# Two experts gathered in one pass of 256 one-hot columns, and the last chunk's transpose moved between the halves of a down product

## The chip, the cores and the metric

One Trainium2 chip, one of its cores. The metric is the device time of one execution in microseconds; the kernel before takes 1893.07 us (median of 3 runs, 1890.76 to 1894.17).

## What is computed

Two layers of a diffusion backbone over 256 latent and 256 context tokens, D_MODEL = 1024. The change touches only the last part, the expert layer of the latents:

```python
logits = (h @ router_w + router_b).astype(jnp.float32)
top_val, top_idx = lax.top_k(logits, TOP_K)
gates = jax.nn.softmax(top_val, axis=-1)
...
for e in range(N_EXPERTS):
    out = out + combine[..., e:e + 1] * swiglu(h, wg[e], wu[e], wd[e])
```

There are 8 experts, TOP_K = 2, swiglu(h) = (silu(h @ wg) * (h @ wu)) @ wd, and each expert is 3584 wide. All data are float32.

## The kernel before, in words

The engines run instruction streams written out by hand and meet through counting semaphores. Every float32 product is made of three: a matrix is split into a float32r part ("hi") and the rest ("lo"), and hi*hi, hi*lo and lo*hi are summed. Weights come in blocks of 128 x 2048 float32 (1 MB). SyncE loads them into six `raw` slots; ScalarE copies a block to `whi` (its function `split`, L1105 to L1110), VectorE makes `wlo` by subtraction (L1451 to L1455) and frees the raw slot. `whi` and `wlo` have three slots (SPLIT), so ScalarE may start on block n only when TensorE is through with block n - 3.

**Experts in rounds.** After the router (L1858 to L1884) VectorE knows each token's place in each expert's list, up to 128 places a round. A round (`round_of`) serves one expert: its tokens are picked out by a product with a one-hot matrix `hot` (two token tiles of 128 x 128, L1886 to L1890), and that is the gather (L983 to L992): for each of the 8 k-tiles of the hidden state four matmuls (hi and lo of two token tiles) into one 128 x 128 piece of PSUM. It comes in two parts of 16 matmuls, each filling one bank. ScalarE copies a part to `ghi`, VectorE makes `glo`. A round then takes 42 blocks (ROUND_BLOCKS): 7 chunks of 512 expert columns, each with gate (2 blocks), up (2 blocks) and down (2 blocks), 12 matmuls of 512 columns a block, so 504 in all (L1022 to L1024 for gate and up, L1052 to L1054 for down). `gate_block` and `down_block` (L108 to L115) give the order of blocks: the down product of chunk c - 1 stands behind gate and up of chunk c.

Between gate and down of a chunk: ScalarE takes silu (L1422), VectorE multiplies with up (`am`, L1959), TensorE transposes `am` in four pieces (`turn`, L1036 to L1041), ScalarE copies these to `athi` (`chunk_hi`), VectorE makes `atlo` (`chunk_lo`, L1947 to L1950), and the down product reads both. `athi` and `atlo` have one buffer.

**Small work spread over the round.** ps[7] serves all of it: scattering the result of the round before (`scatter`, 16 matmuls of 256 columns behind chunks 0 to 3, L994 to L1001) with an addition into `macc` (L1941 to L1944), the transpose of the one-hots behind chunk 4 (L1075 to L1083), then the gather for the next round. Its first half stands behind up of chunk 6, at block 38 of the order; its second half stands behind the last `turn` and ahead of the last down product (L1084 to L1087). `misc` counts TensorE's uses of ps[7], `misc_free` the readings of it.

**Loops.** Each engine runs the 8 rounds as a loop over one round's code, then a loop of 3 more passes, each under a condition, for experts with more than 128 tokens ("crowded"); with this case's inputs none of the three runs. ScalarE issues a Silu on one element at the head of each round (L1412), which loads its table.

```python
turn(NCH - 1)
spare(6)
gather(1, r + 2)
down(NCH - 1)
...
with pe.Fori(0, NEXP) as r:
    round_of(r)
```

Of the kernel before, what the change touches and what calls it, by code (L numbers as in the profile page):

```python
# [28 lines left out]
P = 128  # L29
# [14 lines left out]
NTAB = NEXP + OVER + 1  # L44
# [98 lines left out]
def build(nc, a, out):  # L143
    ctx = ExitStack()
    with ctx:
# [301 lines left out]
        def oin_tile(n):  # L447

            return ps[n] if n < 4 else ps[(0, 1, 7)[(n - 4) % 3]][:, 0:L]

# [54 lines left out]
        def _(pe):  # L505
# [498 lines left out]
            gather(0, 1)  # L1004
            gather(1, 1, bank=0)

            def round_of(r):
# [8 lines left out]
                def chunk_in(c, first, bank):  # L1016
                    for h in range(2):
                        j = block_wait(first + h)
                        for kk in range(4):
                            k = 4 * h + kk  # L1020
                            w = rhs(j, kk * CHUNK)
                            mm(ps[bank][:], ghi[:, k], w[0], start=(k == 0), stop=False)  # L1022
                            mm(ps[bank][:], ghi[:, k], w[1], start=False, stop=False)  # L1023
                            m = mm(ps[bank][:], glo[:, k], w[0], start=False, stop=(k == KT - 1))  # L1024
                        m.then_inc(used, 1)

                def gate(c):
                    if c == 0:
                        pe.wait_ge(misc_free, 7 * r + 2)
                    pe.wait_ge(e_a, NCH * r + (max(c - 1, 0) + 1))  # L1030
                    chunk_in(c, gate_block(c), c % 2)
# [11 lines left out]
                def down(c):  # L1043
                    pe.wait_ge(e_lo, NCH * r + (c + 2))
                    if c == 0:
                        pe.wait_ge(e_y, r + 1)
                    for h in range(2):
                        j = block_wait(down_block(c) + h)
                        for i in range(4):
                            f, n = 2 * h + i // 2, i % 2  # L1050
                            w = rhs(j, (i // 2) * D + n * CHUNK)
                            mm(ps[4 + n][:], athi[:, f], w[0], start=(c == 0 and f == 0), stop=False)  # L1052
                            mm(ps[4 + n][:], athi[:, f], w[1], start=False, stop=False)  # L1053
                            m = mm(ps[4 + n][:], atlo[:, f], w[0], start=False, stop=(c == NCH - 1 and f == 3))  # L1054
                        m.then_inc(used, 1)

                def spare(i):
                    pe.wait_ge(misc_free, 2 + 7 * r + i)

                for c in range(NCH):  # L1060
                    gate(c)
                    if c:
                        turn(c - 1)
                    up(c)
                    if c == NCH - 1:
                        spare(5)
                        gather(0, r + 2)
                    if c:
                        down(c - 1)
                    if c == 0:  # L1070
                        pe.wait_ge(e_y, r + 1)
                    if c < 4:
                        spare(c)
                        scatter(c)
                    if c == 4:  # L1075

                        spare(4)
                        for t in range(2):
                            nc.tensor.transpose(ps[7][:, t * P:(t + 1) * P], hot[:, t].bitcast(F32), ident[:])
                        for t in range(2):  # L1080
                            m = mm(ps[7][:, 256:257], hot[:, t].bitcast(F32), cw[:, t:t + 1],
                                   start=(t == 0), stop=(t == 1))
# [18 lines left out]
        def _(act):  # L1101
# [288 lines left out]
            def split_gathered(h, count, bank=7):  # L1390
                act.wait_ge(misc, count)
                copy(ghi[:, 4 * h:4 * h + 4, :], ps[bank][:].rearrange("p (k c) -> p k c", k=4)).then_inc(g_hi, 1)

            split_gathered(0, 1)
            split_gathered(1, 2, bank=0)
# [10 lines left out]
            def round_of(r):  # L1406
                def chunk_hi(c):
                    act.wait_ge(e_t, NCH * r + c + 1)
                    copy(athi[:], ps[6][:].rearrange("p (k c) -> p k c", k=4)).then_inc(e_hi, 1)
# [3 lines left out]
                for x in range(1, ROUND_BLOCKS):  # L1413
                    if x == 3:
                        act.wait_ge(used, r * ROUND_BLOCKS + O_MOE)
                        act.wait_ge(misc_free, 7 * r + 2)
                        result_hi()
                    for c in range(NCH):
                        if x == gate_block(c) + 4:
                            act.wait_ge(used, r * ROUND_BLOCKS + (O_MOE + gate_block(c) + 2))  # L1420
                            act.wait_ge(e_a, NCH * r + (c + 1))
                            nc.scalar.activation(sg[:], ps[c % 2][:], ACT.Silu).then_inc(e_silu, 1)  # L1422
                        if c < NCH - 1 and x == down_block(c):
                            chunk_hi(c)
                    if x == 30:
                        act.wait_ge(misc, 7 * r + 7)
# [9 lines left out]
            with act.Fori(0, NEXP) as r:  # L1436
                round_of(r)
            crowded = act.value_load(infoi[0:1, 0:1], min_val=0, max_val=OVER)
            with act.Fori(NEXP, NEXP + OVER) as r:
                with act.If(r < crowded + NEXP):  # L1440
                    round_of(r)
# [5 lines left out]
        def _(dve):  # L1447
# [438 lines left out]
            def one_hot(turn):  # L1886
                vv.tensor_copy(cw[:].unsqueeze(2), ctab[:, :, bass.ds(turn, 1)])
                for t in range(2):
                    m = vv.tensor_scalar(hot[:, t], iota[:], ptab[:, t, bass.ds(turn, 1)], None, ALU.is_equal)
# [3 lines left out]
            one_hot(0)  # L1893
# [24 lines left out]
            own.step(vv.memset(ptab[:, :, NTAB - 1:NTAB], -1.0))  # L1918
            own.step(vv.memset(ctab[:, :, NTAB - 1:NTAB], 0.0))
# [3 lines left out]
            def gathered_lo(h, count, bank=7):  # L1923
                dve.wait_ge(g_hi, count)
                k = slice(4 * h, 4 * h + 4)
                vv.tensor_tensor(glo[:, k, :], ps[bank][:].rearrange("p (k c) -> p k c", k=4), ghi[:, k, :].bitcast(F32),  # L1926
                                 ALU.subtract).then_inc(misc_free, 1)

            gathered_lo(0, 1)
            gathered_lo(1, 2, bank=0)  # L1930
# [15 lines left out]
            def round_of(r):  # L1946
                def chunk_lo(c):  # L1947
                    dve.wait_ge(e_hi, NCH * r + c + 1)
                    vv.tensor_tensor(atlo[:], ps[6][:].rearrange("p (k c) -> p k c", k=4), athi[:].bitcast(F32),
                                     ALU.subtract).then_inc(e_lo, 1)  # L1950

                for x in range(1, ROUND_BLOCKS):
                    if x == 3:
                        result_lo_part(2 * r + 2)
                    for c in range(NCH):
# [4 lines left out]
                        if c < NCH - 1 and x == down_block(c):  # L1960
                            chunk_lo(c)
                    if x in (6, 12, 18, 24):
                        q = x // 6 - 1
                        add_scattered(q, 7 * r + (3 + q))
# [6 lines left out]
                chunk_lo(NCH - 1)  # L1971
                split(J_MOE + ROUND_BLOCKS, O_MOE + ROUND_BLOCKS, r, ROUND_BLOCKS)
                gathered_lo(1, 2 * r + 4)

            with dve.Fori(0, NEXP) as r:
                round_of(r)
            crowded = dve.value_load(infoi[0:1, 0:1], min_val=0, max_val=OVER)
            with dve.Fori(NEXP, NEXP + OVER) as r:
                with dve.If(r < crowded + NEXP):
                    round_of(r)  # L1980
            result_lo_part(crowded * 2 + (2 * NEXP + 2))
            for q in range(4):
                add_scattered(q, crowded * 7 + (7 * NEXP + 3 + q), bank=q)
                dve.wait_ge(misc_free, crowded * 7 + (7 * NEXP + 3 + q))
# [211 lines left out]
```

## Time and profile before

| | |
|---|---|
| median of 3 runs | 1893.07 us |
| profiled execution, its own time | 1890.93 us |
| its span, first to last instruction | 1889.0 us |
| part ahead of the first expert matmul | 858.91 us |
| one round, start to start | 126.8 us |
| behind the last round | about 13 us |
| TensorE busy | 97% of the span |

PE is TensorE's matmuls and PEld its weight loads, DVE is VectorE, ACT is ScalarE, SP is SyncE. A line of a timeline reads: start in us, duration, engine, line, operation, what it writes and reads, count. The matmuls overlap, so the distance between two starts tells what one costs; the duration is longer.

### The profile page before, as it was taken

How to read it: one execution, taken by the hardware profiler on the slowest of the kernel's cores; microseconds unless marked ns; L12 is line 12 of the kernel's file. 1: busy time of each engine (PE TensorE's matmuls, PEld its weight loads, DVE VectorE, ACT ScalarE, POOL GpSimd, SP SyncE). 2: the span in 40 equal slices, each digit the busy share in tenths (PEclk: the TensorE clock that was granted, in tenths of full speed). 3: DMA queues.
4: the chain of work that ended last, by engine and by line, in shares of the span. 5: the costliest groups of instructions: out<-in, count | busy, mean ns of one | idle time of the engine just before them, and what ended most of it. 6: DMA issues, size and time to landing. Idle time of an engine off the chain costs nothing.

```text
span 1889.0 us, 23199 instructions
## 1 busy us (share of the span) xinstructions
PE 1826.8 (97%) x8928; PEld 1465.4 (78%) x8928; DVE 1325.6 (70%) x1268; ACT 996.3 (53%) x887; POOL 69.3 (4%) x65
## 2 busy tenths in 40 slices
PE   7999899999999999879999999999999999999997
PEld 2677787888888778577888888888888888888886
DVE  3654834544544557548889888888888888888887
ACT  2422323312222243536777777677777777777774
POOL 2100311000000020020000000000000000000000
PEclk9999999999999999888999999999999999999999
DMA  9454256322222363526989889989989999889894
GB/s 360 170 189 156 92 195 226 112 89 99 81 92 109 112 237 134 223 74 247 357 334 360 346 340 355 353 340 348 349 344 349 337 354 356 337 350 351 339 354 153
DMA packets 68567, 477.09 MB, mean 253 GB/s; under 512 B 7531, under 2 KB 9036, under 8 KB 11548
## 3 DMA queue, kind: packets, MB, share of 16 engines
q1 hardware_dynamic: 66176, 469.79, 65.5%
q0 software_dynamic: 1264, 4.20, 0.7%
q10 hardware_dynamic: 1068, 2.29, 0.4%
q8 instruction: 40, 0.66, 0.1%
q14 instruction: 19, 0.16, 0.0%
HBM read 475.20 MB, written 1.05 MB: 252 GB/s over the span
## 4 chain that ended last, share of the span: by engine, by line
PE 93%; DVE 2%; DMA 2%; POOL 1%; ACT 1%; issue 1%; SPq 0%; DVEq 0%; POOLq 0%; ACTq 0%
PE ps L1022 11%; PE ps L1024 11%; PE ps L1023 11%; PE ps L517 11%; PE ps L519 10%; PE ps L518 10%; PE ps L1052 6%; PE ps L1054 6%; PE ps L1053 6%; PE ps L535 2%; PE ps L990 2%; PE ps L1040 1%; DMA raw<-w_ada 1%; POOL ssum L2002 1%; PE ps L574 1%
## 5 line engine op out<-in xcount | busy, mean ns | idle before, releaser
L1454 DVE TENSOR_TENSOR wlo<-raw,whi 128x2048 fp32r<-128x2048 f32 x397 | 903.3, 2289 | 185.0 <-ACT whi L1103 184.0
L1103 ACT ACTIVATE whi<-raw 128x2048 fp32r<-128x2048 f32 x397 | 755.1, 1917 | 221.7 <-PE ps L1024 98.9
L1022 PE MATMUL ps<-whi,ghi 128*128 128x512 f32 x896 | 359.3, 401 | 1.6 <-DVE glo L1926 1.6
L1024 PE MATMUL ps<-whi,glo 128*128 128x512 f32 x896 | 354.3, 395 | 0.0
L1023 PE MATMUL ps<-wlo,ghi 128*128 128x512 f32 x896 | 354.0, 395 | 0.0
L517 PE MATMUL ps<-hhi,whi 128*128 128x512 f32 (+1 forms) x784 | 289.1, 369 | 4.9 <-DVE hlo L1531 3.3
L519 PE MATMUL ps<-hhi,wlo 128*128 128x512 f32 (+1 forms) x784 | 285.8, 365 | 0.0
L518 PE MATMUL ps<-hlo,whi 128*128 128x512 f32 (+1 forms) x784 | 285.8, 364 | 0.0
L1024 PEld LDWEIGHTS ps<-whi,glo 128*128 128x128 f32 x896 | 169.2, 189 | 39.7
L1022 PEld LDWEIGHTS ps<-whi,ghi 128*128 128x128 f32 x896 | 169.4, 189 | 38.1 <-issue 1.8
L1023 PEld LDWEIGHTS ps<-wlo,ghi 128*128 128x128 f32 x896 | 169.4, 189 | 35.6
L517 PEld LDWEIGHTS ps<-hhi,whi 128*128 128x128 f32 x784 | 148.7, 190 | 42.1 <-issue 19.0
L1052 PE MATMUL ps<-whi,athi 128*128 128x512 f32 x448 | 180.3, 402 | 0.0
L1054 PE MATMUL ps<-whi,atlo 128*128 128x512 f32 x448 | 176.7, 394 | 0.0
L1053 PE MATMUL ps<-wlo,athi 128*128 128x512 f32 x448 | 176.7, 394 | 0.0
L519 PEld LDWEIGHTS ps<-hhi,wlo 128*128 128x128 f32 x784 | 148.5, 189 | 23.8
L518 PEld LDWEIGHTS ps<-hlo,whi 128*128 128x128 f32 x784 | 148.7, 190 | 23.0
L1678 DVE SCALAR_TENSOR_TENSOR res<-ps,emod,res 128x256 f32<-128x256 f32 x176 | 77.1, 480 | 78.2 <-PE ps L519 78.2
L1103 ACT ACTIVATE ahi<-sil 128x512 fp32r<-128x512 f32 x22 | 13.5, 633 | 189.4 <-DVE sil L1687 189.4
L1052 PEld LDWEIGHTS ps<-whi,athi 128*128 128x128 f32 x448 | 84.2, 188 | 27.2 <-issue 8.9
L1054 PEld LDWEIGHTS ps<-whi,atlo 128*128 128x128 f32 x448 | 84.3, 188 | 20.0
L1053 PEld LDWEIGHTS ps<-wlo,athi 128*128 128x128 f32 x448 | 84.4, 188 | 17.5
(278 smaller groups left out, 1694.7 us busy)
## 6 DMA issues: line engine op xcount, KB each, us to landing
raw<-w_moe SPq DMA_DIRECT2D x337, 1024.0 KB, 5.5
raw<-w_ffn SPq DMA_DIRECT2D x33, 1024.0 KB, 5.0
raw<-w_ada SPq DMA_DIRECT2D x24, 1024.0 KB, 5.9
raw<-w_oda SPq DMA_DIRECT2D x24, 1024.0 KB, 5.9
raw<-w_in SPq DMA_DIRECT2D x10, 1024.0 KB, 7.2
raw<-w_oin SPq DMA_DIRECT2D x9, 1024.0 KB, 6.3
raw<-w_out SPq DMA_DIRECT2D x4, 1024.0 KB, 4.8
raw<-w_oout SPq DMA_DIRECT2D x4, 1024.0 KB, 4.8
```

The lines of the kernel that those rows point to most:

```text
L517: mm(dst, w[0], x[0], start=start, stop=False)
L518: mm(dst, w[0], x[1], start=False, stop=False)
L519: return mm(dst, w[1], x[0], start=False, stop=stop)
L1022: mm(ps[bank][:], ghi[:, k], w[0], start=(k == 0), stop=False)
L1023: mm(ps[bank][:], ghi[:, k], w[1], start=False, stop=False)
L1024: m = mm(ps[bank][:], glo[:, k], w[0], start=False, stop=(k == KT - 1))
L1052: mm(ps[4 + n][:], athi[:, f], w[0], start=(c == 0 and f == 0), stop=False)
L1053: mm(ps[4 + n][:], athi[:, f], w[1], start=False, stop=False)
L1054: m = mm(ps[4 + n][:], atlo[:, f], w[0], start=False, stop=(c == NCH - 1 and f == 3))
L1103: return nc.scalar.activation(dst, src, ACT.Copy, scale=scale)
L1454: vv.tensor_tensor(wlo[:, at % SPLIT], raw[:, slot], whi[:, at % SPLIT].bitcast(F32), ALU.subtract).then_inc(raw_free[slot], 1)
L1678: m = vv.scalar_tensor_tensor(out=res[:, d, at], in0=ps[4 + d % 3][:, at], scalar=emod[:, 40 + d, h:h + 1], in1=res[:, d, at], op0=ALU.mul ...
```

## The change

Four things. (1) The one-hots of two consecutive rounds stand side by side, 256 columns, and one gather serves both: four parts of 8 matmuls, two parts in each round (behind up of chunks 5 and 6). The gathered tokens live in `hhi` and `hlo`, idle by then, two pairs in turn. One-hots are made three rounds ahead, at block 9. (2) `athi` and `atlo` get two buffers. (3) The last `turn` moves between the two halves of the down product of chunk 5, and ScalarE's and VectorE's part of it to block 41; nothing stands ahead of the last down product. (4) The loop over rounds now has 2 passes with 4 rounds written out in each, and the crowded rounds are three nested conditions. SyncE's loops stay as they are.

```diff
-NTAB = NEXP + OVER + 1
+NTAB = NEXP + OVER + 3
+TURNS = 4
...
-        cw = sb("cw", [P, 2])
-        hot = sb("hot", [P, 2, P], F32R)
+        cw = sb("cw", [P, TURNS, 2])
+        hot = sb("hot", [P, 2, 2, 2 * P], F32R)
...
-        ghi = sb("ghi", [P, KT, P], F32R)
-        glo = sb("glo", [P, KT, P], F32R)
...
-        athi = sb("athi", [P, 4, P], F32R)
-        atlo = sb("atlo", [P, 4, P], F32R)
+        athi = sb("athi", [P, 2, 4, P], F32R)
+        atlo = sb("atlo", [P, 2, 4, P], F32R)
...
+        def gathered(tile, k, turn):
+
+            at = turn // 2 % 2 * 2 * P + turn % 2 * P
+            return tile[:, k, at:at + P]
+
+        def piece(tile, n, pair):
+
+            return tile[:, 2 * n:2 * n + 2, pair % 2 * 2 * P:pair % 2 * 2 * P + 2 * P]
+
+        def one_hots(t, turn):
+
+            return hot[:, turn // 2 % 2, t, turn % 2 * P:turn % 2 * P + P]
...
-            def gather(h, made, bank=7):
+            def gather(n, pair, made, bank=7):
...
-                for kk in range(4):
-                    k = 4 * h + kk
+                for kk in range(2):
+                    k = 2 * n + kk
...
-                        m = mm(ps[bank][:, kk * P:(kk + 1) * P], src[:, i // 2, k * P:(k + 1) * P], hot[:, i // 2],
-                               start=(i == 0), stop=(i == 3))
+                        m = mm(ps[bank][:, kk * 2 * P:(kk + 1) * 2 * P], src[:, i // 2, k * P:(k + 1) * P],
+                               hot[:, pair % 2, i // 2], start=(i == 0), stop=(i == 3))
...
-            gather(0, 1)
-            gather(1, 1, bank=0)
-
-            def round_of(r):
+            for n in range(4):
+                gather(n, 0, 2, bank=(7, 0, 1, 2)[n])
+
+            def round_of(r, s):
...
                 for c in range(NCH):
                     gate(c)
                     if c:
                         turn(c - 1)
                     up(c)
-                    if c == NCH - 1:
-                        spare(5)
-                        gather(0, r + 2)
+                    if c >= 5:
+                        spare(c)
+                        gather(2 * (s % 2) + c - 5, s // 2 + 1, r + 4)
                     if c:
-                        down(c - 1)
+                        down(c - 1, 0)
+                        if c == NCH - 1:
+                            turn(c)
+                        down(c - 1, 1)
...
-                turn(NCH - 1)
-                spare(6)
-                gather(1, r + 2)
-                down(NCH - 1)
-
-            with pe.Fori(0, NEXP) as r:
-                round_of(r)
+                down(NCH - 1, 0)
+                down(NCH - 1, 1)
+
+            with pe.Fori(0, NEXP // TURNS) as q:
+                for s in range(TURNS):
+                    round_of(q * TURNS + s, s)
             crowded = pe.value_load(infoi[0:1, 0:1], min_val=0, max_val=OVER)
-            with pe.Fori(NEXP, NEXP + OVER) as r:
-                with pe.If(r < crowded + NEXP):
-                    round_of(r)
+            with pe.If(crowded > 0):
+                round_of(NEXP, 0)
+                with pe.If(crowded > 1):
+                    round_of(NEXP + 1, 1)
+                    with pe.If(crowded > 2):
+                        round_of(NEXP + 2, 2)
...
-                        if c < NCH - 1 and x == down_block(c):
+                        if x == (down_block(c) if c < NCH - 1 else ROUND_BLOCKS - 1):
                             chunk_hi(c)
...
-                    if x == 40:
-                        split_gathered(0, 7 * r + 8)
+                    if x in (34, 40):
+                        n = x // 6 - 5
+                        split_gathered(2 * (s % 2) + n, s // 2 + 1, 7 * r + (10 + n))
                     split(J_MOE + x, O_MOE + x, r, ROUND_BLOCKS)
-                chunk_hi(NCH - 1)
                 split(J_MOE + ROUND_BLOCKS, O_MOE + ROUND_BLOCKS, r, ROUND_BLOCKS)
-                split_gathered(1, 7 * r + 9)
...
-            one_hot(0)
+            one_hot(0, 0)
+            one_hot(1, 1)
...
-            gathered_lo(0, 1)
-            gathered_lo(1, 2, bank=0)
+            for n in range(4):
+                gathered_lo(n, 0, n + 1, bank=(7, 0, 1, 2)[n])
+            one_hot(2, 2)
...
-                    if x == 31:
-                        dve.wait_ge(misc, 7 * r + 7)
-                        one_hot(r + 1)
-                    if x == 40:
-                        gathered_lo(0, 2 * r + 3)
+                    if x == 9:
+                        dve.wait_ge(misc, 7 * r + 4)
+                        one_hot(r + 3, s + 3)
+                    if x in (34, 40):
+                        n = x // 6 - 5
+                        gathered_lo(2 * (s % 2) + n, s // 2 + 1, 2 * r + (5 + n))
```

ScalarE and VectorE get the same loops and conditions as TensorE, VectorE's `chunk_lo` moves as `chunk_hi` does, `gathered(hhi, k, s)` stands where `ghi[:, k]` stood, `gate(0)` waits for the gathered parts only where s is even, and the counts of `misc` and `misc_free` are renumbered.

## Rows read from the trace of the kernel before

**Rows 1.** The page, chain that ended last: share of the span by engine.

```profile
PE 93%; DVE 2%; DMA 2%; POOL 1%; ACT 1%; issue 1%; SPq 0%; DVEq 0%; POOLq 0%; ACTq 0%
```

**Rows 2.** Windows, one a round: us, busy by engine, TensorE clock, DMA share, GB/s.

```profile
987.87:1114.66 126.79, 126.79 (x588) 103.41 (x586) 108.45 (x68) 90.63 (x64) 0.00 (x0) 1.00 0.90 347
...
sum 887.79, PE 887.79 PEld 723.55 DVE 758.54 ACT 631.14 POOL 0.00; mean PE 126.83 PEld 103.36 DVE 108.36 ACT 90.16 POOL 0.00
```

**Rows 3.** Waits of the round 987.87 to 1114.66: us, times, longest us.

```profile
DVE wlo L1454 <- ACT whi L1103: 19.7, 24, 1.4
ACT whi L1103 <- PE ps L1024: 12.4, 13, 1.3
```

**Rows 4.** Timeline of TensorE, first half of a round's gather (16 matmuls).

```profile
1099.32 0.22 PE L990 MATMUL ps<-hot,hkhi 128*128 128x128 f32 x1
...
1101.05 0.45 PE L1052 MATMUL ps<-whi,athi 128*128 128x512 f32 x1
```

**Rows 5.** Timeline of TensorE, last transpose, second half of the gather (16 matmuls).

```profile
1106.67 0.60 PE L1040 MATMUL ps<-ident,am 128*128 128x128 f32 x4
1107.03 0.31 PE L990 MATMUL ps<-hot,hkhi 128*128 128x128 f32 x1
...
1108.98 0.50 PE L1052 MATMUL ps<-whi,athi 128*128 128x512 f32 x1
```

**Rows 6.** Timeline of TensorE, 256-column scatters in the tail, at either clock.

```profile
1879.28 0.28 PE L998 MATMUL ps<-hott,yhi 128*128 128x256 f32 x1
1879.39 0.28 PE L999 MATMUL ps<-hott,ylo 128*128 128x256 f32 x1
...
1880.22 0.41 PE L999 MATMUL ps<-hott,ylo 128*128 128x256 f32 x1
1880.43 0.41 PE L998 MATMUL ps<-hott,yhi 128*128 128x256 f32 x1
```

**Rows 7.** Timeline of TensorE, 128-column gathers ahead of the rounds, at the lower clock.

```profile
851.11 0.41 PE L990 MATMUL ps<-hot,hkhi 128*128 128x128 f32 x1
851.32 0.41 PE L990 MATMUL ps<-hot,hklo 128*128 128x128 f32 x1
```

**Rows 8.** Timelines of VectorE and ScalarE about the end of that round.

```profile
1103.68 4.64 DVE L1454 TENSOR_TENSOR wlo<-raw,whi 128x2048 fp32r<-128x2048 f32 x2 [1.11 <-ACT whi L1103]
1108.24 0.68 DVE L1949 TENSOR_TENSOR atlo<-ps,athi 128x512 fp32r<-128x512 f32 x1
...
1101.25 0.60 ACT L1103 ACTIVATE ghi<-ps 128x512 fp32r<-128x512 f32 x1 [2.60 <-PE ps L990]
```

**Rows 9.** Timelines ahead of the first round: VectorE's one-hots and last part, TensorE.

```profile
847.27 0.48 DVE L1889 TENSOR_SCALAR hot<-iota,ptab 128x128 fp32r<-128x128 f32 x2
847.66 2.48 DVE L1897 TENSOR_TENSOR hklo<-ps,hkhi 128x512 fp32r<-128x512 f32 x4
...
861.27 2.29 DVE L1454 TENSOR_TENSOR wlo<-raw,whi 128x2048 fp32r<-128x2048 f32 x1 [2.62 <-ACT whi L1103]
...
858.91 0.79 PE L1022 MATMUL ps<-whi,ghi 128*128 128x512 f32 x1 [1.62 <-DVE glo L1926]
```

**Rows 10.** Timeline of TensorE where one pass of the loop ends.

```profile
1114.43 0.39 PE L1054 MATMUL ps<-whi,atlo 128*128 128x512 f32 x1
1114.66 0.39 PE L1022 MATMUL ps<-whi,ghi 128*128 128x512 f32 x1
```

**Rows 11.** DMA queues: 987.87 to 1748.88 (loads and all queues), 860 to 990 (instructions).

```profile
q1 hardware_dynamic: 36284, 264.23, 90.6%
raw<-w_moe SPq DMA_DIRECT2D x252, 1024.0 KB, 5.1
...
q8 instruction: 5, 0.08, 0.2%
```

**Rows 12.** Timeline of the tail: VectorE's last part of the result, TensorE's first scatter.

```profile
1876.58 1.41 DVE L1936 SCALAR_TENSOR_TENSOR ylo<-ps,wslot,yhi 128x512 fp32r<-128x512 f32 x2 [2.95 <-ACT yhi L1399]
1878.71 0.38 PE L998 MATMUL ps<-hott,yhi 128*128 128x256 f32 x1 [2.88 <-DVE ylo L1936]
```

More of the change, by code:

```diff
@@ L1021, in chunk_in @@
                             w = rhs(j, kk * CHUNK)
-                            mm(ps[bank][:], ghi[:, k], w[0], start=(k == 0), stop=False)
-                            mm(ps[bank][:], ghi[:, k], w[1], start=False, stop=False)
-                            m = mm(ps[bank][:], glo[:, k], w[0], start=False, stop=(k == KT - 1))
+                            mm(ps[bank][:], gathered(hhi, k, s), w[0], start=(k == 0), stop=False)
+                            mm(ps[bank][:], gathered(hhi, k, s), w[1], start=False, stop=False)
+                            m = mm(ps[bank][:], gathered(hlo, k, s), w[0], start=False, stop=(k == KT - 1))
                         m.then_inc(used, 1)
                 def gate(c):
-                    if c == 0:
-                        pe.wait_ge(misc_free, 7 * r + 2)
+                    if c == 0 and s % 2 == 0:
+                        pe.wait_ge(misc_free, 7 * r + 4)
                     pe.wait_ge(e_a, NCH * r + (max(c - 1, 0) + 1))
@@ L1041, in turn, with down @@
                     m.then_inc(e_t, 1)
[L1043 to L1055, printed above, removed]
+                def down(c, h):
+                    if h == 0:
+                        pe.wait_ge(e_lo, NCH * r + (c + 2))
+                        if c == 0:
+                            pe.wait_ge(e_y, r + 1)
+                    j = block_wait(down_block(c) + h)
+                    for i in range(4):
+                        f, n = 2 * h + i // 2, i % 2
+                        w = rhs(j, (i // 2) * D + n * CHUNK)
+                        mm(ps[4 + n][:], athi[:, (s + c) % 2, f], w[0], start=(c == 0 and f == 0), stop=False)
+                        mm(ps[4 + n][:], athi[:, (s + c) % 2, f], w[1], start=False, stop=False)
+                        m = mm(ps[4 + n][:], atlo[:, (s + c) % 2, f], w[0], start=False,
+                               stop=(c == NCH - 1 and f == 3))
+                    m.then_inc(used, 1)
                 def spare(i):
-                    pe.wait_ge(misc_free, 2 + 7 * r + i)
+                    pe.wait_ge(misc_free, 7 * r + (4 + i))
                 for c in range(NCH):
@@ L1388, in _, with split_gathered @@
                 copy(hkhi[:, i // 2, (i % 2) * 512:(i % 2) * 512 + 512], ps[i][:]).then_inc(t_hi, 1)
-            def split_gathered(h, count, bank=7):
+            def split_gathered(n, pair, count, bank=7):
                 act.wait_ge(misc, count)
-                copy(ghi[:, 4 * h:4 * h + 4, :], ps[bank][:].rearrange("p (k c) -> p k c", k=4)).then_inc(g_hi, 1)
-            split_gathered(0, 1)
-            split_gathered(1, 2, bank=0)
+                copy(piece(hhi, n, pair), half(ps[bank][:])).then_inc(g_hi, 1)
+            for n in range(4):
+                split_gathered(n, 0, n + 1, bank=(7, 0, 1, 2)[n])
             def result_hi():
@@ L1404, in _, with round_of @@
             act.wait_ge(e_lo, 1)
-            def round_of(r):
+            def round_of(r, s):
                 def chunk_hi(c):
                     act.wait_ge(e_t, NCH * r + c + 1)
-                    copy(athi[:], ps[6][:].rearrange("p (k c) -> p k c", k=4)).then_inc(e_hi, 1)
+                    copy(athi[:, (s + c) % 2], ps[6][:].rearrange("p (k c) -> p k c", k=4)).then_inc(e_hi, 1)
                 nc.scalar.activation(idle[:], eps[:], ACT.Silu)
@@ L1415, in round_of @@
                         act.wait_ge(used, r * ROUND_BLOCKS + O_MOE)
-                        act.wait_ge(misc_free, 7 * r + 2)
+                        act.wait_ge(misc_free, 7 * r + 4)
                         result_hi()
@@ L1917, in _, with gathered_lo @@
                 own.step(vv.tensor_reduce(info[:, 1 + i:2 + i], obc[:, 0], AX.X, ALU.add))
-            own.step(vv.memset(ptab[:, :, NTAB - 1:NTAB], -1.0))
-            own.step(vv.memset(ctab[:, :, NTAB - 1:NTAB], 0.0))
+            own.step(vv.memset(ptab[:, :, NEXP + OVER:NTAB], -1.0))
+            own.step(vv.memset(ctab[:, :, NEXP + OVER:NTAB], 0.0))
             own.step(vv.tensor_reduce(info[:, 0:1], ov[:], AX.X, ALU.add))
             vv.tensor_copy(infoi[:], info[:]).then_inc(r_tab, 1)
-            def gathered_lo(h, count, bank=7):
+            def gathered_lo(n, pair, count, bank=7):
                 dve.wait_ge(g_hi, count)
-                k = slice(4 * h, 4 * h + 4)
-                vv.tensor_tensor(glo[:, k, :], ps[bank][:].rearrange("p (k c) -> p k c", k=4), ghi[:, k, :].bitcast(F32),
+                vv.tensor_tensor(piece(hlo, n, pair), half(ps[bank][:]), piece(hhi, n, pair).bitcast(F32),
                                  ALU.subtract).then_inc(misc_free, 1)
-            gathered_lo(0, 1)
-            gathered_lo(1, 2, bank=0)
+            for n in range(4):
+                gathered_lo(n, 0, n + 1, bank=(7, 0, 1, 2)[n])
+            one_hot(2, 2)
             dve.wait_ge(zeroed, 3)
@@ L1959, in round_of @@
                             vv.tensor_tensor(am[:], sg[:], ps[2 + c % 2][:], ALU.mult).then_inc(e_a, 1)
-                        if c < NCH - 1 and x == down_block(c):
+                        if x == (down_block(c) if c < NCH - 1 else ROUND_BLOCKS - 1):
                             chunk_lo(c)
```

53 lines of the change are left out of this document (30 added, 23 removed).

## The prediction

> **What bounds the kernel now.** I read the chain of waits first: 93% of the time that set the end lies on TensorE [rows 1]. Next come windows cut at the first gate matmul of each round: the seven rounds behind the first take 126.83 us each, TensorE is busy in all of it at full clock, VectorE in 108.36 us, ScalarE in 90.16 us, the transfers fill 90% of their engines at 347 GB/s [rows 2]. The waits of one round have no line of TensorE: VectorE waits 19.7 us for ScalarE, and ScalarE 12.4 us for TensorE, since it may not overwrite a block in use [rows 3]. So in the rounds TensorE is the bound, the two others run at its pace, and a microsecond taken from TensorE's stream is a microsecond of the kernel as long as nobody else becomes late. The timeline then prices the stream.
>
> **The gather.** The first half, 16 matmuls of 128 columns, takes from 1099.32 to 1101.05 us = 1.73 us, 0.11 us each [rows 4]. The second takes 1.95 us, from 1107.03 to 1108.98 [rows 5]: the same work and 0.22 us in which the last down product waits for `atlo`. Both together: 3.68 us a round.
>
> The new gather has 8 matmuls of 256 columns in each of two parts. A 256-column float32r matmul with the same kind of weights is the scatter: 0.11 to 0.12 us from one start to the next at full clock, and 0.21 us at the lower clock [rows 6]; the 128-column gather also takes 0.21 us at the lower clock [rows 7]. So 128 columns cost what 256 do, at both levels, and the second 128 come free. I take 0.118 us: 16 x 0.118 = 1.89 us a round, a saving of 3.68 - 1.89 = 1.79 us. Cutting the down product in two adds a change of matmul kind, about 0.05 us. Net 1.74 us a round, and 8 rounds (the last gathers too): **-13.9 us**.
>
> A rule speaks against this. The Trainium skill, page TensorE: Matmul & The Clock Gate, section Back-to-back issue gap, gives about 81 ns for a 128-column matmul in a sustained stream and 262 cycles for one of 256 columns. By these figures the gathers would go from 2.6 to 1.75 us a round, and the sum would gain only some 7 us of the 13.9. The trace has 0.11 us for the first [rows 4], so the row decides.
>
> **The last transpose.** It leaves its old place with its cover (the second gather) and has the second half of the chunk-5 down product instead, 12 matmuls or 2.8 us (half of the 5.62 us between 1101.05 and 1106.67) [rows 4, 5]. Who is late next? In the clock of the round in rows 4: with a gather of 8 x 0.118 = 0.94 us, down begins at 1100.26, the transpose at 1103.07, the second half at 1103.43, the last down at 1106.28. ScalarE's gathered copy comes 0.79 us earlier (1101.25 before [rows 8]), so VectorE's block 40, which waited for ScalarE at 1103.68 [rows 8], starts at about 1102.9 and ends at 1105.2. `atlo`, 0.68 us [rows 8], then ends at 1105.9: 0.4 us ahead of need. Block 41 on ScalarE is queued behind the copy of the transpose (0.6 us, as the gathered copy in rows 8) and ends at 1106.1; VectorE's part of it at 1108.45, wanted at 1109.07. I cost this at nothing; it is the thinnest cover of the change. At block 34, where a gathered part is new in ScalarE's and VectorE's queues, the same count leaves 0.7 us. The one-hots (0.5 us on VectorE [rows 9]) move from block 31 to 9; VectorE idles 126.8 - 108.4 = 18 us a round [rows 2], mostly right behind such places, so I cost this at nothing too. SyncE's queue and GpSimd's are passed by nothing; SyncE loads the same blocks in the same order. Transfers have to make 347 x 126.83 / 125.1 = 352 GB/s.
>
> **Ahead of the rounds.** VectorE makes a second pair of one-hots before `hklo`: 0.39 us for the two comparisons (847.27 to 847.66 [rows 9]) and a small copy, together about 0.5 us, straight on the path. The gather there is 32 matmuls before and after at the lower clock, the same price by rows 6 and 7. VectorE has four parts to subtract rather than two, the first three while the fourth is computed. The third pair of one-hots falls into VectorE's wait of 2.62 us for ScalarE [rows 9]. **+0.5 us** (bounds 0 and 1.5, the second if two more subtractions of 0.7 us are not hidden).
>
> **The loop.** Before, TensorE goes back to the head of its loop without a gap: 0.23 us from the last down matmul to the first gate matmul [rows 10], the normal distance, at each of the 7 crossings. The instruction queues are empty between 987.87 and 1748.88 (q1 is the only one listed), and 5 packets came in during the first round [rows 11]: one round's code stays on the engine. After, the body is four rounds, some 4,700 matmuls and weight loads on TensorE (588 + 586 in a round [rows 2]). Whether they stay, no row shows; if not, code streams in during all rounds, and the one jump back, from round 3 to round 4, waits for a fetch. From below that costs 0 (rows 10). From above it costs one landing under load, 5.1 us for a 1 MB load [rows 11]. Nearest in kind is the tail, where TensorE gets from its last matmul through the three untaken conditions to the scatter, idle for 2.88 us [rows 12]. I take **+2.5 us**. ScalarE and VectorE jump too, at nearly the same time, and ScalarE no longer has a gathered part there.
>
> The Trainium skill, page Runtime: NRT & Kernel Launch, section Instruction fetch mechanics, says that TensorE holds 2048 instructions and that a taken branch to code not held forces a fetch. By it one round stays, four don't. The empty queues agree for one round; no run shows it for four.
>
> **The tail.** The scatter starts at 1878.71, `ylo` ended at 1877.99: TensorE came 0.7 us late out of its three conditions [rows 12]. One condition takes the place of three passes, but jumps over three rounds. I take **-0.3 us** (bounds -0.7 and +1.5).
>
> **Sum.** -13.9 + 0.5 + 2.5 - 0.3 = -11.2 us. The profiled execution took 1890.93 us with its span of 1889.0, so 1879.7; the median of the runs is 2.14 us above it, so **1881.9 us**.
>
> **Rivals.** (a) The jump back is free, or nearly: 1879.4 us. For it: seven free crossings. Against it: they were over code that was there. Chance 0.22. (b) The new places are too tight: `atlo` or a block is late by half a microsecond and more in each round, on which TensorE waits; 8 x 0.5 = 4 us back, 1886 us. For it: 0.4 us of cover. Chance 0.13. (c) Nothing is gained: a 256-column gather takes twice what a 128-column one does, or the transfers can't exceed 347 GB/s. Then 1893 to 1896 us. Against it: rows 6 and 7, and a DMA share of 90% with both slot waits on the compute side. Chance 0.04. (d) Slower: code has to be streamed in all eight rounds, at 5 packets a round [rows 11] 35 more than now, and TensorE stands still for each. A packet takes 0.2% of 16 engines over 130 us, divided by 5 = 0.83 us; uncovered, 35 x 0.83 = 29 us, so 1911 us. It turns the sign from 11.2 / 35 = 0.32 us a packet on. Against it: the first round, with its five packets, took 987.87 - 858.91 = 128.96 us, 2.1 us over the others, of which 8 matmuls at the lower clock (0.43 us apart, twice the 0.21 of 256 columns [rows 6], not 0.23 [rows 10]) are 1.6. Chance 0.05. My forecast has the rest, 0.56.
>
> **How the numbers follow.** The range takes in (a) with a full 14.5 us of saving, 1877.5, and (b), up to 1886.5; it leaves out (c), (d) and the corners, less than 2 in 10. A measurement can tell 0.2%, 3.8 us, from no change; the forecast, (a) and (b) lie beyond that. Faster: 0.56 + 0.22 + 0.13 = 0.91; same takes (c), 0.04; slower (d), 0.05.
>
> **What would show it.** Right: gather rows of 128x256 about 0.12 us apart, 16 a round; seven rounds of about 125.1 us but for one; `atlo` of the last chunk done before the second half of down ends; instruction packets in the rounds; a gap of 1 to 4 us on TensorE and no releaser at the head of the fifth round; first gate matmul 0.5 us later. Wrong: a wait of TensorE for `wlo`, `atlo` or a gathered part in every round, ScalarE waiting for loads, or gaps spread over the rounds at packet borders.

## The result, and the profile after

The changed kernel takes 1868.43 us (median, 1866.83 to 1870.84), the kernel before 1891.91 in the same comparison: ratio 0.9881, 95% interval 0.9867 to 0.9895, or 23.5 us less. The sign was forecast, the size not: 11.2 us were forecast, and the time lies below the range (1877.5 to 1886.5). The profiled execution took 1869.9 us with a span of 1868.0, 21.0 us less than that of before.

The windows of the rounds, with the columns of [rows 2]:

```profile
986.54:1110.05 123.51, 123.51 (x571) 101.49 (x570) 108.47 (x68) 89.18 (x63) 0.00 (x0) 1.00 0.97 354
...
1233.51:1358.31 124.80, 123.67 (x571) 101.31 (x570) 107.87 (x67) 87.56 (x62) 0.00 (x0) 1.00 0.97 358
1358.31:1484.78 126.47, 124.18 (x570) 101.47 (x571) 108.89 (x68) 91.95 (x66) 0.00 (x0) 1.00 0.90 347
1484.78:1608.24 123.46, 123.46 (x571) 101.48 (x570) 108.47 (x68) 89.18 (x63) 0.00 (x0) 1.00 0.95 357
```

A round takes 123.5 us, 3.33 less than the 126.83 of [rows 2], where 1.74 were forecast. The rounds on either side of the jump back take 1.30 and 2.97 us more: the jump costs 4.27 us, where 2.5 were taken. The gather, in the timeline of TensorE, is as forecast, 0.12 us apart:

```profile
1079.76 0.28 PE L1002 MATMUL ps<-hot,hkhi 128*128 128x256 f32 x1
1079.88 0.28 PE L1002 MATMUL ps<-hot,hklo 128*128 128x256 f32 x1
...
1080.60 0.28 PE L1002 MATMUL ps<-hot,hklo 128*128 128x256 f32 x1
```

Two parts of 0.96 us stand where 3.68 us stood [rows 4, 5], a gain of 1.76 us. What wasn't forecast is in the other matmuls. Groups by line, TensorE, 1113.4 to 1230, the kernel before (count, busy us, mean ns of one matmul's duration, idle):

```profile
L1023 PE MATMUL ps<-wlo,ghi 128*128 128x512 f32 x112 | 44.2, 394 | 0.0
L1053 PE MATMUL ps<-wlo,athi 128*128 128x512 f32 x45 | 17.8, 395 | 0.0
```

and after:

```profile
L1035 PE MATMUL ps<-wlo,hhi 128*128 128x512 f32 x107 | 41.7, 390 | 0.0
L1065 PE MATMUL ps<-wlo,athi 128*128 128x512 f32 x51 | 19.9, 391 | 0.0
```

The same matmuls of 512 columns, with the same streamed tiles, take 4 ns less each. Measured from start to start over all rounds (neighbours without a wait), gate and up went from 232.4 to 228.3 ns (about 315 such pairs a round, 1.3 us) and down from 232.8 to 229.3 (154, 0.5 us). TensorE then waits a little more at the heads of four down products (292 ns rather than 234, 0.2 us a round). 1.76 + 1.8 - 0.2 = 3.4 us: that closes the round.

The jump, at 1358 us, in the timelines of TensorE, ScalarE and VectorE:

```profile
1356.78 0.40 PE L1066 MATMUL ps<-whi,atlo 128*128 128x512 f32 x1
1358.31 0.49 PE L1034 MATMUL ps<-whi,hhi 128*128 128x512 f32 x1 [1.13 <-issue]
...
1363.61 0.50 PE L1034 MATMUL ps<-whi,hhi 128*128 128x512 f32 x1 [2.29 <-DVE wlo L1475]
...
1357.92 1.28 ACT L1430 ACT_TABLE_LOAD   x1 [4.29 <-issue]
...
1361.26 4.49 DVE L1475 TENSOR_TENSOR wlo<-raw,whi 128x2048 fp32r<-128x2048 f32 x2 [5.30 <-ACT whi L1121]
```

"issue" is time in which an engine waits for nothing that the profile shows. TensorE stands 1.13 us that way, but ScalarE 4.29 us, then loads its table; VectorE waits for its `whi`, and TensorE for `wlo` of the round's second block. The dearer half of the jump comes by ScalarE. The instruction queues, empty in these rounds before [rows 11], now carry code (987 to 1731 us):

```profile
q8 instruction: 30, 0.49, 0.3%
q14 instruction: 16, 0.13, 0.0%
```

The page Runtime: NRT & Kernel Launch of the Trainium skill, section Instruction fetch mechanics, says that a taken branch whose target isn't in the current window has to wait for a fetch. The packets and the 4.27 us agree with it. The seven jumps back over one round's code had no such wait [rows 10].

The last transpose, timelines of TensorE and VectorE in the round from 986.54:

```profile
1101.35 0.60 PE L1052 MATMUL ps<-ident,am 128*128 128x128 f32 x4
...
1104.55 0.39 PE L1064 MATMUL ps<-whi,athi 128*128 128x512 f32 x1
...
1103.43 0.68 DVE L1971 TENSOR_TENSOR atlo<-ps,athi 128x512 fp32r<-128x512 f32 x1
```

`atlo` is done at 1104.11, 0.44 us ahead of the last down product (the forecast had 0.4), and the wait of 0.22 us is gone.

The tail, first in the chain, then on TensorE:

```profile
1856.80 0.75 DVE ylo L1958
```

```profile
1857.59 0.39 PE L1010 MATMUL ps<-hott,yhi 128*128 128x256 f32 x1 [2.22 <-DVE ylo L1958]
```

The scatter starts 0.04 us behind `ylo`, where it was 0.7 us late [rows 12].

### The profile page after: what moved, and what is told of

Read it like the earlier page. It is cut to its first block, busy times and chain, and to the rows that moved or that the text cites. A ratio compares the mean times of both kernels' runs of the same rounds, so it can differ in the third digit from the quotient of the medians.

```text
span 1868.0 us, 22879 instructions
## 1 busy us (share of the span) xinstructions
PE 1802.2 (96%) x8800; PEld 1451.0 (78%) x8800; DVE 1327.2 (71%) x1276; ACT 988.2 (53%) x883; POOL 68.8 (4%) x65
## 4 chain that ended last, share of the span: by engine, by line
PE 92%; DVE 3%; issue 1%; ACT 1%; DMA 1%; POOL 1%; ACTq 0%; DVEq 0%; POOLq 0%
PE ps L1034 11%; PE ps L1036 11%; PE ps L529 11%; PE ps L1035 11%; PE ps L531 11%; PE ps L530 11%; PE ps L1064 6%; PE ps L1066 5%; PE ps L1065 5%; PE ps L547 2%; PE ps L1052 1%; POOL ssum L2028 1%; PE ps L1002 1%; PE ps L586 1%; DMA raw<-w_oda 1%
## 5 line engine op out<-in xcount | busy, mean ns | idle before, releaser
L1034 PE MATMUL ps<-whi,hhi 128*128 128x512 f32 x896 | 356.2, 398 | 5.5 <-DVE wlo L1475 2.3
L1036 PE MATMUL ps<-whi,hlo 128*128 128x512 f32 x896 | 351.2, 392 | 0.0
L1035 PE MATMUL ps<-wlo,hhi 128*128 128x512 f32 x896 | 350.0, 391 | 0.0
L1034 PEld LDWEIGHTS ps<-whi,hhi 128*128 128x128 f32 x896 | 168.7, 188 | 40.2 <-issue 3.8
L1036 PEld LDWEIGHTS ps<-whi,hlo 128*128 128x128 f32 x896 | 168.6, 188 | 36.9
L1035 PEld LDWEIGHTS ps<-wlo,hhi 128*128 128x128 f32 x896 | 168.9, 188 | 32.9
```

The costliest lines, as they stand in the source:

```text
L1034: mm(ps[bank][:], gathered(hhi, k, s), w[0], start=(k == 0), stop=False)
L1035: mm(ps[bank][:], gathered(hhi, k, s), w[1], start=False, stop=False)
L1036: m = mm(ps[bank][:], gathered(hlo, k, s), w[0], start=False, stop=(k == KT - 1))
```

## The experiments

Fourteen runs. Times are medians against the kernel before on the same chip; where only one execution was timed it says so. "Distance" is from one 512-column matmul's start to the next of the same kind, mean over all rounds (two figures are the lowest and highest of the source lines), and addresses are bytes within a partition as the program was placed: `whi` and `wlo` (streamed) at 65664 and 90240, `hhi` and `hlo` at 114816 and 131200, `ghi` 210176, `athi` 222464 before and 217408 after. `hhi`, `ghi` and `athi` are what TensorE holds as weights while `whi` or `wlo` streams; "weights" below means them.

### One part at a time: loop, place, transpose

```diff
-            with pe.Fori(0, NEXP) as r:
-                round_of(r)
+            with pe.Fori(0, NEXP // TURNS) as q:
+                for s in range(TURNS):
+                    round_of(q * TURNS + s)
```

> The kernel before with the loops alone changed: 2 passes of 4 written-out rounds and nested conditions. The 512-column matmuls of the rounds start 232.5 ns apart before and 228.8 ns after the change, 504 of them a round, which is 1.9 us a round that my prediction doesn't have. Theory A, the place of the gathered tiles (and of the doubled transposed tiles) in SBUF sets the distance: here it stays 232.5 ns, the rounds stay 126.8 us, and the one jump back costs 4 to 5 us, so about 1896 us, slower by 0.2%. Rival B, the written-out code sets the distance: 228.8 ns here, rounds of 125.0 us, 8 x 1.9 - 4.5 = 10.5 us faster, 1881 us.

Measured: 1897.49 us against 1892.23, ratio 1.003 (1.0015 to 1.0044). Distances 232.4 to 232.9 ns, rounds of 126.9 us but for the two at the jump, 129.07 and 129.70, together 5.1 us more. Theory A stands, B falls. The waits about that jump (1370 to 1384 us: us, times, longest):

```profile
ACT L1417 <- issue: 6.5, 1, 6.5
...
PE ps L1023 <- issue: 2.0, 1, 2.0
```

Writing four rounds out and keeping one jump is a small loss by itself, 0.3%.

```diff
-                            mm(ps[bank][:], ghi[:, k], w[0], start=(k == 0), stop=False)
+                            mm(ps[bank][:], hhi[:, k, 0:P], w[0], start=(k == 0), stop=False)
...
-                copy(ghi[:, 4 * h:4 * h + 4, :], ps[bank][:].rearrange("p (k c) -> p k c", k=4)).then_inc(g_hi, 1)
+                copy(hhi[:, 4 * h:4 * h + 4, 0:P], ps[bank][:].rearrange("p (k c) -> p k c", k=4)).then_inc(g_hi, 1)
```

> The kernel before, with the gathered tokens in hhi and hlo (columns 0 to 127) and nothing else; ghi and glo stay allocated, so that athi and atlo stay where they were. Theory A, place of the weights of a matmul: gate and up matmuls (336 a round) fall from 232.5 to about 228 ns, down matmuls (168) stay at 232.6, 1.5 us a round, 12 us in all, 1880 us. Rival B, the code: no distance changes, 1892 us. A third, C: the place of one tile moves the distance of all matmuls, down too: 1877 us.

Measured: 1885.63 us, ratio 0.9964 (0.9952 to 0.9976). Groups of TensorE, 1113.4 to 1230:

```profile
L1023 PE MATMUL ps<-wlo,hhi 128*128 128x512 f32 x112 | 43.7, 390 | 0.0
...
L1053 PE MATMUL ps<-wlo,athi 128*128 128x512 f32 x47 | 18.5, 395 | 0.0
```

Gate and up fall to 227.7 ns, down stays at 232.6: the place of each tile counts for its own matmuls. The rounds take 125.86 us, only 0.97 less; the matmuls gave 1.5. The rest went into the step from up to down, 326 ns rather than 234, five times a round: VectorE has its block for the down product ready with little to spare, and a faster TensorE meets it there. The down product now starts 146 ns behind the end of VectorE's block each time, and before it started 165 to 171 ns behind.

```diff
                     if c:
-                        down(c - 1)
+                        down(c - 1, 0)
+                        if c == NCH - 1:
+                            turn(c)
+                        down(c - 1, 1)
...
-                turn(NCH - 1)
                 spare(6)
                 gather(1, r + 2)
```

Shown is the order of the products alone.

> As gathered_in_hidden, but ghi and glo are gone from SBUF, athi and atlo have two buffers and the last transpose stands between the halves of the down product of chunk 5; the gather of 128 columns in two halves stays, its second half ahead of the last down product. Against gathered_in_hidden the move itself should give back the wait of 0.22 us at the last down product less 0.05 to 0.1 us for cutting the product in two: about 0.1 us a round, 1 us in all. If theory A holds for each tile by itself, the down matmuls fall to 229.5 ns here too, another 0.5 us a round, 4 us in all. If the move makes someone late, TensorE waits at the last down product and the round is longer.

Measured: 1884.48 us, ratio 0.996 (0.9946 to 0.9974), rounds of 125.65 us, 0.2 less than gathered_in_hidden. The wait at the last down product is gone. Down stays at 232.5 ns, although `athi` had moved (to 214272): being elsewhere isn't enough.

```diff
-            with pe.Fori(0, NEXP // TURNS) as q:
-                for s in range(TURNS):
-                    round_of(q * TURNS + s, s)
+            for s in range(TURNS):
+                round_of(s, s)
```

with TURNS = 8.

> The changed kernel with all eight rounds written out and no loop on TensorE, ScalarE and VectorE (SyncE keeps its loop). Theory: the gap of 4.3 us ahead of the fifth round is the jump back to code that has to be fetched; without a jump it goes, 1864 us. Rival: the gap is a page of instructions fetched under load and comes with written-out code as well: 1868 us or more.

Measured: 1866.22 us, ratio 0.9869 (0.9852 to 0.9885), no gap at any round. But the rounds take 123.86 us, not 123.5, and down is back at 233 ns. The only tiles that moved are those behind `cw`, which had grown by 32 bytes, `athi` and `atlo` among them.

### What in the place counts

```diff
+        ghi_low = hhi[:].rearrange("p k t -> p (k t)")[:, 0:KT * P].rearrange("p (k c) -> p k c", k=KT)
...
-                            mm(ps[bank][:], ghi[:, k], w[0], start=(k == 0), stop=False)
+                            mm(ps[bank][:], ghi_low[:, k], w[0], start=(k == 0), stop=False)
```

> As gathered_in_hidden, but the gathered tiles lie one behind another in the first 4 KB of hhi and of hlo, as they did in ghi and glo (step of 512 bytes from tile to tile, where gathered_in_hidden has 2048). Theory A1, the region of SBUF counts (114816 here, 210176 in the kernel before): gate and up matmuls at 227.7 ns as in gathered_in_hidden, rounds of 125.9 us. Rival A2, the step between successive weight tiles counts: 232.4 ns, rounds of 126.8 us.

Measured: 1883.16 us in one execution (before: 1890.1), 227.4 to 228.1 ns for gate and up, rounds of 125.9 us. The step between tiles, 512 or 2048 bytes, doesn't matter.

```diff
-                            mm(ps[4 + n][:], athi[:, f], w[0], start=(c == 0 and f == 0), stop=False)
+                            mm(ps[4 + n][:], hhi[:, f, P:2 * P], w[0], start=(c == 0 and f == 0), stop=False)
```

> As gathered_in_hidden, and the transposed tiles too are put into hhi and hlo (columns 128 to 255 of the first four k tiles) in place of athi and atlo. If the place of the weights counts tile by tile, the down matmuls fall from 232.6 to about 227.5 ns as well: 168 x 5 ns = 0.8 us a round less whatever TensorE then waits for VectorE at the heads of the down products (already 5 x 0.09 us a round in gathered_in_hidden): rounds of 125.1 to 125.5 us. If the down product has its distance from something else (the results in two banks in turn), it stays at 232.6 ns.

Measured: 1878.04 us in one execution. Down falls to 227.2 to 228.5 ns, rounds of 125.11 us.

```diff
+        pad = sb("pad", [P, 16])
         ghi = sb("ghi", [P, KT, P], F32R)
```

> The kernel before with a pad of 64 bytes ahead of ghi, so that ghi, glo, athi and atlo all lie 64 bytes further up (addresses of 64 modulo 128 rather than 0, which is what athi and atlo have in the changed kernel, with 229.3 ns; with 96 modulo 128, in after_eight, they have 233). Theory A1, region: nothing changes, 232.4 ns and 126.8 us a round. Rival A3, alignment: gate, up and down fall to 229 to 230 ns, 1.5 us a round.

Measured: 1880.43 us in one execution; gate and up at 228.6 to 230.4 ns, down at 229.5 to 230.4, rounds of 125.7 to 125.9 us. The region theory A1 falls; low bits of the address count.

```diff
+        athi = sb("athi", [P, 2, 4, P], F32R)
+        atlo = sb("atlo", [P, 2, 4, P], F32R)
         macc = sb("macc", [P, KT, L])
```

> The changed kernel with athi and atlo allocated ahead of macc (address 171456, 64 modulo 128) and not at the end (217408, 64 modulo 128); all behind them lies 8 KB further up. A1, region: down matmuls fall from 229.3 to 227 or 228 ns, up to 0.3 us a round, 1866 us. A3, alignment modulo 128 decides: they stay at 229.3, 1868 us.

Measured: 1872.01 us, ratio 0.9899 (0.9879 to 0.9919). Down at 233.3 ns: neither theory. 171456 and 217408 are both 64 modulo 128, so if low bits count, it is by more than 128: they are 192 and 64 modulo 256.

### A scan within one kernel

The eight rounds are written out, so each can have its tiles at another place.

Against after_eight:

```diff
-TURNS = 8
+TURNS = 4
...
-                            m = mm(ps[7][:, 256:257], one_hots(t, s).bitcast(F32), cw[:, s, t:t + 1],
+                            m = mm(ps[7][:, 256:257], one_hots(t, s).bitcast(F32), cw[:, s % TURNS, t:t + 1],
...
-            for s in range(TURNS):
+            for s in range(NEXP):
                 round_of(s, s)
```

> after_eight once more, with cw kept at its four pairs, so that athi and atlo lie where they lie in the changed kernel (217408; in after_eight they lay 32 bytes further up and the down matmuls took 233 rather than 229.3 ns). If the place makes the difference, rounds of 123.5 us without a jump: 3.6 us below the changed kernel in the jump alone, 1864 us. If the down matmuls had become slower by the code being written out eight times, 233 ns and 1866 us again.

Measured: 1865.07 us, ratio 0.9863 (0.9847 to 0.988), all rounds behind the first 123.50 us, down at 228.1 to 230.7 ns. So the 32 bytes had made after_eight's down product slow, and the jump is gone.

```diff
+        def placed(tile, s, c):
+            first = 8 * (s % NEXP) + (s + c) % 2 * 4 * P
+            return tile[:, first:first + 4 * P].rearrange("p (k c) -> p k c", k=4)
```

> eight_same_place with the place of athi and atlo shifted by 32 bytes more in each round (0 to 224 bytes from 217408 and 221760). If the low bits of the address decide, the down matmuls take 229 ns in round 0 and 233 in round 1, as in after_mid or after_eight, and the pattern repeats with 64 or 128 bytes. If it is something that the whole program has, all rounds have one distance.

> The same with 256 bytes more in each round (0 to 1792 from 217408 and 223296). If only the low bits decide, all rounds have the same distance; if higher ones do (a region or bank), some rounds have 227 and others 233 ns.

sweep256 has 64 in place of 8. Windows of the second to the fifth round of sweep32 (shifts of 32, 64, 96 and 128 bytes):

```profile
986.53:1110.71 124.18, 124.18 (x571) 101.39 (x570) 108.66 (x68) 89.50 (x63) 0.00 (x0) 1.00 0.97 355
1110.71:1234.07 123.36, 123.36 (x571) 101.45 (x570) 108.52 (x68) 89.49 (x63) 0.00 (x0) 1.00 0.96 356
1234.07:1358.04 123.97, 123.97 (x572) 101.47 (x570) 108.68 (x68) 89.50 (x63) 0.00 (x0) 1.00 0.97 356
1358.04:1482.22 124.18, 124.18 (x571) 101.42 (x570) 108.61 (x68) 89.49 (x63) 0.00 (x0) 1.00 0.95 357
```

and of sweep256 (256 and 512 bytes):

```profile
988.26:1111.81 123.55, 123.55 (x572) 101.45 (x570) 108.60 (x68) 89.54 (x63) 0.00 (x0) 1.00 0.93 357
1111.81:1235.32 123.51, 123.51 (x572) 101.46 (x571) 108.60 (x68) 89.50 (x63) 0.00 (x0) 1.00 0.95 355
```

One round of sweep32 is 0.6 to 0.8 us shorter than its neighbours; the rounds of sweep256 are alike, with 229.4 to 229.5 ns each. (One execution each: 1869.27 and 1867.59 us.) The distances of the down product in sweep32, with `whi` and `wlo` at 128 modulo 256:

| address of the weights modulo 256 | 64 | 96 | 128 | 160 | 192 | 224 | 0 | 32 |
|---|---|---|---|---|---|---|---|---|
| that less the address of `whi` | -64 | -32 | 0 | 32 | 64 | 96 | 128 | 160 |
| mean distance, ns | 229.4 | 233.2 | 228.6 | 232.9 | 233.3 | 234.0 | 232.6 | 233.4 |

All the kernels above fall into it: `ghi` and `athi` before at 0 (232.5), `hhi` at 128 (227.7), shift64 at 64 (228.6 to 230.4), after_eight at 96 (233), after_mid at 192 (233.3), turn_alone at 0 (232.5), the changed kernel at 64 (229.3).

### Confirmed, and weights against streamed tile

```diff
+        pad = sb("pad", [P, 32])
         ghi = sb("ghi", [P, KT, P], F32R)
```

> The kernel before with one pad of 128 bytes ahead of ghi and nothing else: ghi, glo, athi and atlo, the weights of all 504 matmuls a round, then lie at addresses of 128 modulo 256 (0 before, 64 in shift64). Theory M, the weights' address modulo 256 decides (fast at 64 and 128, slow at 0, 32, 96, 160, 192 and 224): gate, up and down at 227 to 228.5 ns, as in all_low, where they also lie at 128: rounds of 125.1 us, 1878 us. If the region had a part in all_low, they are at 229 or above: 125.7 us a round, 1882 us.

Measured: 1879.82 us, ratio 0.9935 (0.9923 to 0.9947). Groups of TensorE, 1113.4 to 1230:

```profile
L1024 PE MATMUL ps<-wlo,ghi 128*128 128x512 f32 x111 | 43.2, 389 | 0.0
...
L1054 PE MATMUL ps<-wlo,athi 128*128 128x512 f32 x48 | 18.7, 389 | 0.0
```

Distances of 227.3 to 228.6 ns and rounds of 125.13 us, by 128 unused bytes. That is half of the change's gain without any of its parts.

Against eight_same_place:

```diff
+        pad = sb("pad", [P, 16])
         athi = sb("athi", [P, 2, 4, P], F32R)
```

> eight_same_place with a pad of 64 bytes ahead of athi and atlo, which then lie at 128 modulo 256 rather than 64. Theory M: the down matmuls fall from 229.3 to 228 ns or a little above, 0.1 to 0.2 us a round, rounds of 123.3 to 123.4 us and about 1864 us. It can't be told from eight_same_place (1865.1) by its time; the distances tell.

Measured: 1864.85 us, ratio 0.9856 (0.9841 to 0.987), rounds of 123.33 us, down at 228.5 ns. Windows of the second and third round, in shift128 and here:

```profile
987.59:1112.69 125.10, 125.06 (x587) 103.07 (x586) 108.42 (x68) 90.60 (x64) 0.00 (x0) 1.00 0.94 351
1112.69:1237.82 125.13, 125.09 (x588) 103.08 (x586) 108.42 (x68) 90.59 (x64) 0.00 (x0) 1.00 0.94 352
```

```profile
986.79:1110.12 123.33, 123.33 (x572) 101.46 (x571) 108.61 (x68) 89.50 (x63) 0.00 (x0) 1.00 0.95 355
1110.12:1233.45 123.33, 123.33 (x571) 101.45 (x570) 108.59 (x68) 89.50 (x63) 0.00 (x0) 1.00 0.96 361
```

Its time can't be told from that of eight_same_place. Both medians lie below the changed kernel's (0.9881), but their intervals touch its interval; that they are faster rests on the rounds without a jump.

```diff
+        pad = sb("pad", [P, 16])
         whi = sb("whi", [P, SPLIT, BLK], F32R)
...
-        eps = sb("eps", [P, 1])
-        idle = sb("idle", [P, 1])
-        ones = sb("ones", [P, 1])
+        small = sb("small", [P, 3])
+        eps, idle, ones = (small[:, i:i + 1] for i in range(3))
```

Three small tiles made into one give the 64 bytes back, so that all tiles behind them, `ahi` and `ghi` too, stay in place.

> The kernel before with whi, wlo, hhi and hlo 64 bytes further up (192 modulo 256, 128 before); ghi and athi stay at 0. In the dense part ahead of the experts whi and wlo are the weights and hhi and hlo stream past, both moved alike, and the distance before is 227.7 to 228.2 ns. If the weights' address alone decides, it rises to 233 ns there. If it is the distance between the addresses of weights and streamed tile, it stays at 228, since both moved together. In the rounds both say 232 to 233 ns.

Measured: 1892.25 us in one execution. The dense part, 400 to 650 us, by groups. Before:

```profile
L517 PE MATMUL ps<-hhi,whi 128*128 128x512 f32 x238 | 92.8, 390 | 0.0
...
L517 PE MATMUL ps<-ahi,whi 128*128 128x512 f32 x128 | 50.5, 394 | 0.0
```

and in weights_shift64:

```profile
L517 PE MATMUL ps<-hhi,whi 128*128 128x512 f32 x240 | 93.4, 389 | 0.0
L517 PE MATMUL ps<-ahi,whi 128*128 128x512 f32 x128 | 49.8, 389 | 0.0
```

In this part `whi` is the weights and `hhi` or `ahi` (the hidden state between the products) streams. `whi` and `wlo` have moved by 64 bytes, and `hhi` with them. The weights now lie at 192 modulo 256, a slow place in the scan, and the distance is 226.7 ns throughout. So it isn't the weights' address alone that counts but its difference from the streamed tile's. For `hhi` that is 0 in both kernels. For `ahi`, at 192 in both, it was -64 before and is now 0, and the distance fell from 229.2 to 226.7 ns: the two fast columns of the table once more, in another part of the program. In the rounds the difference had become 64, as in the column 192: 233.2 ns, and rounds of 127.13 us. The streamed tile's address alone doesn't decide either, since it stood still in the scan.

## Why the prediction was wrong

**The gather** was right in mechanism and size: 1.76 us a round against 1.79. Over all rounds a 128-column matmul takes 111 ns before and a 256-column one 120 ns after, so the second 128 columns cost 9 ns; the smaller gain of some 7 us that the prediction set beside its own didn't come. With the place made equal, all of the change without the jump is worth 125.13 - 123.33 = 1.80 us a round (shift128 against eight_shift64), beside the 1.74 forecast. That the two agree to 0.06 us is in part luck: gate and up are 0.7 ns slower in the second (228.3 against 227.6, 0.2 us a round), and TensorE waits about as much less at the heads of the down products.

**The step that failed** stands before it: "a microsecond taken from TensorE's stream is a microsecond of the kernel" was followed by pricing only the gather. The sum has no term for the other 504 matmuls, which puts their change at nothing without a reason. That the gathered tokens move to `hhi` and `hlo`, and that `athi` moves because tiles ahead of it change size, was read in the change and got no price, not even a nothing with its reason; every rival kept the distance of 0.23 us too. What the runs showed in its place: the distance fell by 4.1 ns at gate and up and 3.5 ns at down, because the weights came to lie at another difference from the streamed tile modulo 256 bytes. That gave 1.8 us a round before a small wait, some 13 us in eight rounds, more than the whole forecast. The trace of before had the hint: in the dense part (400 to 650 us) the matmuls lay 227.2 ns apart with `hhi` and 229.2 with `ahi`, those of the rounds 232.5, with the same number of columns.

**The last transpose**: right, 0.44 us of cover against 0.4; rival (b) didn't come in this place. A small part of it came elsewhere, at the heads of the down products, where VectorE is met by a faster TensorE (0.2 us a round).

**Ahead of the rounds**: from `ptab` to the first gate matmul 12.60 us rather than 12.34, +0.3 us against +0.5. The first gate matmul comes 2.2 us later in the profile, but it lies between 856.7 and 863.2 us in the profiles of the fourteen runs; most of that is no effect of the change.

**The loop**: +4.27 us against +2.5, inside the bounds. The term was too small because it was made for TensorE; ScalarE stood four times as long as TensorE at the same jump. The row that it was taken from, the 2.88 us ahead of the first scatter, was a poor guide, since most of it was a wait for `ylo`: after the change the same place has 2.22 us, with TensorE ready in time. Rival (a), the free jump, falls; rival (d) too: 46 instruction packets in six rounds without a gap other than at the jump.

**The tail**: -0.7 us against -0.3, the lower bound.

The lower end of the range isn't what its text says: rival (a) with 14.5 us of saving is 14.5 - 13.9 = 0.6 us below 1879.4, so 1878.8 and not 1877.5. The result lies below either.

Together: 8 x 3.33 = 26.6, less 4.27, less 0.3, plus 0.7 us is 22.7 us. The medians differ by 23.5; the profiled executions by 21.0, of which the late start takes 1.9.

## What to carry to other kernels

When a change moves or resizes a tile, compare the distance between equal matmuls in different stages of the trace of before; a stage that is 2% slower than another with the same shapes is a price that the change may shift without meaning to. Price a jump by each engine, since the one with the least code in flight isn't always the one that is late. Judge a rewrite against the old kernel with the same placement, or its gain is credited to the wrong part.

## What the runs showed of the hardware

A float32r matmul of 512 columns with fresh 128 x 128 weights took 226.7 to 228.6 ns from start to start, on the mean of a stage, where weights and streamed tile had the same address modulo 256 bytes, 229.2 to 229.8 where the weights lay 64 bytes lower, and 232.4 to 234 in the six other cases of 32 bytes each. The scan was one execution, for a down product only. Of its cases 0, -64, -32, 64 and 128 stand in other kernels too; 32, 96 and 160 in the scan alone. shift128 confirms the fast case on all 504 matmuls of a round, with 1879.82 us over six executions. Why the difference counts was not settled, nor why some of the first ten matmuls behind a change of kind take up to 233 ns even where the difference is 0, while all later ones take 226.7.

A jump back over four written-out rounds cost 4.27 us (5.1 in unroll_alone), the larger part of it by way of ScalarE; the jump back over one round cost nothing that the trace shows.
